# State-space mixer: scratch in memory relaid, a Toeplitz table, store slots, modulation tiles, slots for squares

**Profiler page.** One profiled execution on the slowest core, in us unless ns is written; L12 is line 12 of the kernel. 1 busy time (PEld: TensorE's weight loads), 2 busy tenths in 40 slices (PEclk: granted clock), 3 DMA queues, 4 the chain that ended last, 5 costly groups with the idle time before them and its releaser, 6 DMA issues.

```text
span 2631.3 us, 34925 instructions; the slowest of 8 cores (2600.3 to 2631.3 us)
## 1 busy us (share of the span) xinstructions
PE 2388.0 (91%) x11465; PEld 1079.2 (41%) x11465; DVE 1326.5 (50%) x2519; ACT 952.5 (36%) x1431; POOL 185.0 (7%) x354
## 2 busy tenths in 40 slices
PE   1899999996787999999999999898998888989997
PEld 0344444442232444444444444343443333434446
DVE  4695236427876833553261134477365762435114
ACT  2445123315334531441161135344376453332111
POOL 0000100010000000000100000000000000001100
PEclk9999999997987999999999999899999999989999
DMA  8655676671322777777764457766567554448532
GB/s 244 158 137 107 136 145 148 129 133 25 57 41 46 147 150 143 138 146 143 138 103 74 69 81 169 165 125 117 105 147 187 105 101 92 69 89 175 104 61 74
DMA packets 151041, 310.48 MB, mean 118 GB/s; under 512 B 64576, under 2 KB 67008, under 8 KB 150864
## 3 DMA queue, kind: packets, MB, share of 16 engines
q0 software_dynamic: 50400, 161.67, 40.1%
q1 hardware_dynamic: 100464, 146.58, 18.4%
HBM read 439.64 MB, written 30.20 MB: 179 GB/s over the span
## 4 chain that ended last, share of the span: by engine, by line
PE 76%; DVE 10%; DMA 4%; issue 4%; SPq 3%; ACT 2%; DVEq 0%; ACTq 0%
PE ps L379 76%; SPq L419 3%; DVE xT_sb L395 2%; DVE HB L395 2%; DVE Ureg L395 1%; DVE Yreg L400 1%; DVE Yreg L395 1%; DMA xT_sb<-xT 1%; DMA HB<-Kd_scr 1%; DVE Ureg L400 1%; DMA Ud_scr<-Yreg 1%; DMA HA<-Kd_scr 1%; DVE consts L853 1%; ACT L390 1%; ACT sqt L390 0%
## 5 line engine op out<-in xcount | busy, mean ns | idle before, releaser
L379 PE MATMUL ps<-HA,ring 128*128 128x512 bf16 x3584 | 825.3, 387 | 30.6 <-ACT Yreg L390 8.2
L379 PE MATMUL ps<-HB,ring 128*128 128x512 bf16 x3072 | 689.8, 384 | 0.0
L379 PE MATMUL ps<-Ureg,ring 128*128 128x512 bf16 x2720 | 625.9, 384 | 21.1 <-DVE Ureg L395 17.6
L379 PEld LDWEIGHTS ps<-HA,ring 128*128 128x128 bf16 x3584 | 350.4, 99 | 465.6 <-issue 75.6
L395 DVE TENSOR_TENSOR Ureg<-ps,Ureg 128x512 bf16<-128x512 f32 (+1 forms) x384 | 264.6, 689 | 521.3 <-PE ps L379 456.3
L390 ACT ACTIVATE Ureg<-ps 128x512 bf16<-128x512 f32 (+1 forms) x416 | 246.0, 596 | 717.1 <-PE ps L379 666.2
L379 PEld LDWEIGHTS ps<-HB,ring 128*128 128x128 bf16 x3072 | 301.9, 99 | 367.6 <-issue 23.9
L379 PEld LDWEIGHTS ps<-Ureg,ring 128*128 128x128 bf16 x2720 | 265.4, 98 | 347.6 <-issue 39.4
L390 ACT ACTIVATE Yreg<-ps 128x512 f32<-128x512 f32 (+2 forms) x200 | 115.6, 579 | 598.3 <-PE ps L379 571.3
L395 DVE TENSOR_TENSOR sqt<-ps,Yreg 128x512 bf16<-128x512 f32 (+1 forms) x168 | 111.5, 665 | 434.5 <-ACT Yreg L390 412.6
L379 PE MATMUL ps<-sqt,consts 128*128 128x512 bf16 (+1 forms) x392 | 157.9, 408 | 100.8 <-ACT sqt L390 98.7
(11 more groups left out here) (92 smaller groups left out, 1054.2 us busy)
## 6 DMA issues: line engine op xcount, KB each, us to landing
ring<-win_r POOLq DMA_DIRECT2D x176, 512.0 KB, 6.3
ring<-ada_r SPq DMA_DIRECT2D x128, 512.0 KB, 4.8
ring<-wout_r POOLq DMA_DIRECT2D x112, 352.0 KB, 5.1
xT_sb<-xT SPq DMA_DIRECT2D x32, 256.0 KB, 9.2
Xs_scr<-xT_sb SPq DMA_DIRECT2D x16, 512.0 KB, 7.2
ring<-glu_r POOLq DMA_DIRECT2D x16, 512.0 KB, 5.6
xT_sb<-Xs_scr SPq DMA_DIRECT2D x16, 512.0 KB, 5.5
outT<-xT_sb SPq DMA_DIRECT2D x24, 256.0 KB, 8.2
```

Of the source, the lines that this page charges most:

```text
L379: P.op("pe", lambda e: e.matmul(o.ap, l.ap, r.ap, start=start, stop=stop), reads=keys(l, r), writes=keys(o), cost=max(0.8 * l.n, r.n / 2.4 ...
```

**Old kernel.**

| what | value |
|---|---|
| time, median of 3 runs | 2622.36 us (2619.11 to 2842.42) |
| the profiled execution's own time | 2632.87 us |
| its span, slowest core | 2631.3 us (cores from 2600.3 to 2631.3) |
| TensorE / VectorE / ScalarE busy | 91% / 50% / 36% |
| hardware queue (SyncE issues) | 100464 packets, 146.58 MB, 18.4% of 16 engines |
| software queue (weights, GpSimd issues) | 50400 packets, 161.67 MB, 40.1% |
| packets under 512 B | 64576 of 151041 |
| tile of the Toeplitz table from `Kd_scr`, 64 KB each | 64 issues, 4.1 us (half 0) and 7.1 us (half 1) to landing |
| `Cd_scr`, 512 KB in one issue | 8 issues, 6.6 us and 7.7 us |
| `Ud_scr` stores, 256 KB each | 16 issues, 9.1 us (half 0) and 6.5 us (half 1) |
| `Yd_scr` reload, 256 KB each | 16 issues, 5.0 us |

**Task.**

```python
def sublayer(x, fn, mod_k, g_pre, g_post, res_weight):
    shift, scale, gate = mod_k[:, 0, None, :], mod_k[:, 1, None, :], mod_k[:, 2, None, :]
    h = rmsnorm(x, g_pre) * (1.0 + scale) + shift
    y = rmsnorm(fn(h), g_post)
    return x + res_weight * gate * y

def swiglu(h, w_in, w_out):                       # hidden width 2816
    a, b = jnp.split(h @ w_in, 2, axis=-1)
    return (jax.nn.silu(a) * b) @ w_out

def s5_mixer(u, ...):                             # u = h @ ssm_w_in, 64 groups of 16 channels
    lam_bar = jnp.exp(lam * dt)                   # 64 complex states per group
    b_bar = ((lam_bar - 1.0) / lam)[..., None] * bmat
    bu = jnp.einsum('gpn,bsgn->bsgp', b_bar, ug)
    _, states = lax.associative_scan(combine, (a_seq, bu), axis=1)
    y = jnp.einsum('gnp,bsgp->bsgn', cmat, states).real.reshape(bsz, s_len, SSM_WIDTH)
    y = y + d_skip * uf
    g = jax.nn.gelu(y)
    a, b = jnp.split(g @ w_glu, 2, axis=-1)
    return a * jax.nn.sigmoid(b)
```

**Patch.** The projection's weight columns and the GLU's weight rows are permuted on the host so that a scratch row holds one (group, position, channel) line of 128 chunks. Input, output and Toeplitz tile of a block then move in one transfer each; the Toeplitz tiles are expanded once, in the set-up, into a table `Td`. `ssm_in` stores from 8 slots (half 0) and 5 slots (half 1) in place of 2. `pre_norm` writes its squares into a part of `rstd`. The loops `wout` of sublayers 2 and 3 feed modulation tiles, so that fewer are left for the stretch of the mixer. The scheduler's cost of a SyncE issue becomes 400 ns in place of 60.

```diff
-    Ud = [nc.dram_tensor("Ud_scr%d" % p, [1024, 1024], BF16, kind="Internal").ap() for p in range(2)]
-    Yd = [nc.dram_tensor("Yd_scr%d" % p, [1024, 1024], BF16, kind="Internal").ap() for p in range(2)]
+    Ud = [nc.dram_tensor("Ud_scr%d" % p, [8192, 128], BF16, kind="Internal").ap() for p in range(2)]
+    Yd = [nc.dram_tensor("Yd_scr%d" % p, [8192, 128], BF16, kind="Internal").ap() for p in range(2)]
+    Td = nc.dram_tensor("Td_scr", [128, 8192], BF16, kind="Internal").ap()
...
-                 chan=chan, batch=batch, cost=530.0 if q == "pool" else 60.0, nbytes=nbytes, cls=cls, tgt=tgt, after=after)
+                 chan=chan, batch=batch, cost=530.0 if q == "pool" else 400.0, nbytes=nbytes, cls=cls, tgt=tgt, after=after)
...
             for nn in range(2):
                 for k in range(8):
-                    q = sq_slot()
+                    q = RS.b(6144 + (k % 2) * 1024, [[1, 512]])
                     act(q, x_at(k, p * HS + nn * 512), AF.Square)
                     mm(PS(6 + nn), ones, q, start=(k == 0), stop=(k == 7), cls=-1)
...
+            kv = Kd.rearrange("n (g e) -> n g e", e=240)
+            tv = Td.rearrange("p (g c) -> p g c", c=128)
+            bt = bat()
+            for j in range(8):
+                dma("sp", tv[j * 16:(j + 1) * 16], kv[:, :, (7 - j) * 16:(7 - j) * 16 + 128], "s5t", bt, 524288, cls=2,
+                    reads=[("Kd", 0, 64 * GRAN)], writes=[("Td", j * GRAN, (j + 1) * GRAN)])
...
         def ssm_in(p):
-            R, base = (Y, 0) if p == 0 else (U, 32768)
+            R, base, slots = (Y, 0, 8) if p == 0 else (U, 32768, 5)
+            uv = Ud[p].rearrange("(m j q) c -> m q j c", j=8, q=128)
             for mt in range(8):
                 if mt % 2 == 0:
                     slot = ring_load(d_ssmin[mt // 2], 2048)
-                us = base + (mt % 2) * 2048
+                us = base + (mt % slots) * 2048
...
-                dma("sp", Ud[p][mt * 128:(mt + 1) * 128, :], R.b(us, [[1, 1024]]), ("ud", mt % 2), bat(), 262144,
+                dma("sp", uv[mt], R.b(us, [[128, 8], [1, 128]]), ("ud", mt), bat(), 262144,
...
-                b = bat()
-                for j in range(8):
-                    dma("sp", X.b(o_u8 + (blk % 2) * 4096, [[128, 16], [1, 128]], j * 16, 16), uv[:, blk * 16:(blk + 1) * 16, j, :],
-                        ("u8", blk % 2), b, 65536, reads=[("Ud%d" % p, blk * 2 * GRAN, (blk + 1) * 2 * GRAN)])
+                dma("sp", X.b(o_u8 + (blk % 2) * 4096, [[1024, 2], [1, 1024]]), uv[:, blk * 2:(blk + 1) * 2, :],
+                    ("u8", blk % 2), bat(), 524288, reads=[("Ud%d" % p, blk * 2 * GRAN, (blk + 1) * 2 * GRAN)])
...
-                b = bat()
-                for j in range(8):
-                    dma("sp", HT.b(o_T, [[128, 16], [1, 128]], j * 16, 16), kv[:, blk * 16:(blk + 1) * 16, (7 - j) * 16:(7 - j) * 16 + 128],
-                        "tt", b, 65536, reads=[("Kd", blk * 16 * GRAN, (blk + 1) * 16 * GRAN)])
+                dma("sp", HT.b(o_T, [[1, 2048]]), Td[:, blk * 2048:(blk + 1) * 2048], "tt", bat(), 524288, reads=[("Td", 0, 8 * GRAN)])
...
-                b = bat()
-                for j in range(8):
-                    dma("sp", yv[:, blk * 16:(blk + 1) * 16, j, :], X.b(ys, [[128, 16], [1, 128]], j * 16, 16), ("yd", blk % 2), b, 65536,
-                        writes=[("Yd%d" % p, blk * 2 * GRAN, (blk * 2 + 2) * GRAN)])
+                dma("sp", yv[:, blk * 2:(blk + 1) * 2, :], X.b(ys, [[1024, 2], [1, 1024]]), ("yd", blk % 2), bat(), 524288,
+                    writes=[("Yd%d" % p, blk * 2 * GRAN, (blk * 2 + 2) * GRAN)])
...
         def load_g(p):
+            gv = Yd[p].rearrange("(m j q) c -> m q j c", j=8, q=128)
             for k in range(8):
-                dma("sp", H[0].b(k * 2048, [[1, 1024]]), Yd[p][k * 128:(k + 1) * 128, :], ("g", k), bat(), 262144,
+                dma("sp", H[0].b(k * 2048, [[128, 8], [1, 128]]), gv[k], ("g", k), bat(), 262144,
...
-        wout(2, 0, 0.0)
+        wout(2, 0, 0.6)
...
-        wout(2, 1, 0.0)
+        wout(2, 1, 0.6)
...
-        wout(3, 0, 0.0)
+        wout(3, 0, 0.6)
```

More of the change, by code:

```diff
@@ L958, in s5 @@
             HT = H[p]
-            kv = Kd.rearrange("n (g e) -> n g e", e=240)
-            uv = Ud[p].rearrange("(g n) (j c) -> n g j c", n=16, j=8)
-            yv = Yd[p].rearrange("(g n) (j c) -> n g j c", n=16, j=8)
+            uv = Ud[p].rearrange("(m p g) c -> p m (g c)", p=128, g=8)
+            yv = Yd[p].rearrange("(m p g) c -> p m (g c)", p=128, g=8)
             u8 = lambda blk, gl: X.b(o_u8 + (blk % 2) * 4096 + gl * 256, [[1, 128]])
@@ L1186, in prep_shared @@
     out["ident_c"] = np.eye(128, dtype=f)
-    out["ssmin_r"] = np.ascontiguousarray(np.asarray(inp["ssm_w_in"], f)[0].reshape(8, 128, 4, 256).transpose(2, 1, 0, 3)).reshape(4, 128, 2048)
-    wg = np.asarray(inp["ssm_w_glu"], f)[0].reshape(8, 128, 2, 8, 128)
+    wi = np.asarray(inp["ssm_w_in"], f)[0].reshape(1024, 8, 8, 16).transpose(0, 1, 3, 2).reshape(8, 128, 4, 256)
+    out["ssmin_r"] = np.ascontiguousarray(wi.transpose(2, 1, 0, 3)).reshape(4, 128, 2048)
+    wg = np.asarray(inp["ssm_w_glu"], f)[0].reshape(8, 8, 16, 2048).transpose(0, 2, 1, 3).reshape(8, 128, 2, 8, 128)
     out["glu_r"] = np.ascontiguousarray(wg.transpose(3, 1, 0, 2, 4)).reshape(8, 128, 2048)
```

**Outcome.** The edit saved 2.5% of the run time.

The kernel after takes 0.9753 of the time before, 95% interval 0.9729 to 0.9777: a median of 2558.85 us against 2622.95 us, or 65 us less by the ratio. It is faster, by 2.5%. The ratios leave out executions in which one die or both ran at a lower clock and took some per cent longer (one of the four of each kernel here, 2842.42 and 2888.39 us). The profiled executions differ by more than the ratio, 2631.3 to 2557.3 us of span on core 0, since the one before was above its median; the traces are therefore used for where the time went, and the ratios for how much.

The account below looks back on a forecast made before the run. TensorE was taken to bound the kernel (91% of the span). Store slots 8, transfer waits 32, clock 11 and squares 5, less 10 lost, gave 46 us: 2576 us, between 2552 and 2612.

Parts of the forecast that it names:

- The larger chance, 0.53: Whole kernel: chance that the time changes by within 2%, beside 0.42 for faster by over 2% and 0.05 for slower.
- The squares: Own slots for the squares: a quarter of 19.4 us was to be won, 5 us.
- The transfers: State-space stretches: three quarters of 42 us of transfer waits gone, 32 us, and half of the clock loss, 11 us.
- The 8 us for the store slots: Input projection, where two store slots fill up: more slots were to end a TensorE wait of 8.2 us.
- The 10 us against: Projection's store and output's reload in 256-byte pieces, plus the new table's pass through memory in the set-up: 10 us lost.
- The modulation tiles, forecast at nothing: Moved modulation tiles ride on VectorE under matmuls, worth nothing by themselves.
- The feared way to the other side: Built order shifts, waits move to the 256-byte reload, table's 8192 pieces delay first weights: 2640 us; slower had chance 0.05.

**Why the prediction was right in direction, and where its sum was wrong.**

The main cause of the 65 us is a pair of independent gains behind 1600 us of the span. Putting the scratch layout and the single transfers alone into the kernel before gave 0.9874 of its time (33 us). Giving `pre_norm` its own slots for squares alone gave 0.9920 (21 us), and taking those slots away from the kernel after cost 24 us. 33 and 21 to 24 are 54 to 57 of the 65 us. The other parts, each undone by itself in the kernel after, gave nothing that can be measured: the scheduler's issue cost at 60 ns 0.9776, two store slots 0.9731, the modulation tiles left beside the mixer 0.9755, against 0.9753. The 8 to 11 us that stay over are inside the intervals of the ratios, and the cores explain most of them. The metric is the slowest of eight cores. By the median over all cores in the executions that the ratios use, the kernel before takes 2609.7 us, the kernel after 2549.4, the layout alone 2576.0 and the own slots alone 2584.0: 60.3 us in all, of which the two gains are 33.7 + 25.7 = 59.4. In the profiled executions, the time from the first half's first projection store to the second half's is 311 to 327 us before, by core, and 293 to 300 after, so the slowest core won more there than the median one.

- **Forecast 46 us, measured 65.** The time lay inside the range, and the direction was right, but the sum came out low, by one term above all. The larger chance, 0.53, lay on a change within 2%, and the change was 2.5%.
- **The squares were mis-sized: 5 us forecast, 21 to 24 measured.** The forecast took a quarter of TensorE's 19.4 us of waits on ScalarE's squares. That step failed twice. First, 13.6 of those us lie in one stretch of 22 us, behind the second half's `glu` (the mixer's gating matmuls) and the first 88 matmuls of the last sublayer's `wout` (the network's second projection), and there the whole stretch hangs on one thing. `wout` had filled its four PSUM banks (the memory that matmuls write to) and could not write the squares that free them, because the two slots for squares were taken by a norm that stands earlier in the program. The row names the producer TensorE happened to wait for, ScalarE's square; what was missing was other work, held back by a buffer it shared with the norm. Second, the waits are only the idle part: the 18 matmuls in that stretch ran at a granted clock of 0.57, and took 9.5 us. With own slots, TensorE does 103 matmuls in 22 us there, at a clock of 1.00.
- **The transfers were sized about right, in part by luck.** Waits for tile, input and output of 42 us and a clock of 0.94 and 0.90 were to give 32 + 11 us, less 10 lost elsewhere: 33 us. The layout alone gave 33 us (27 to 39). But the terms by themselves were not met. In the kernel after the waits for tile and input fell from 34.6 to 4.8 us and the wait for the output did not fall (7.4 to 7.8 us), together 29.4 us for the forecast's 32. The clock of the two mixer stretches rose to 0.99 and 0.98, and the same matmuls there are busy for 16.4 us less, for the forecast's 11. That is 46 us on the cores that were traced, the slowest of an execution above the median and of one at it, against 33 by the ratio; how much of the difference is that choice of core, and how much was lost elsewhere, is not shown. As the trace reads, the output's wait stays because the last block's store and its reload have to land one after the other, and all that TensorE has left there are `glu` matmuls that need the reload.
- **The 8 us for the store slots did not come from the slots.** The wait was real, but with two slots in the kernel after it is 3.0 us and the time is the same. SyncE's list runs in order, and the store, its data ready, stood for 4.3 us behind eight loads that took 5.52 us to issue; as one load they take 0.36 us. The single transfers took most of this wait away: with the layout alone, and two slots, it was 4.2 us.
- **The 10 us against did not show as such.** The first half's 256 KB projection store, now in 256-byte pieces, landed in a median of 7.6 us (9.1 before), the second half's in 6.8 (6.5 before), and the reload in 5.2 us (5.0 before):

```profile
HA<-Yd_scr SPq DMA_DIRECT2D x16, 256.0 KB, 5.2
...
Ud_scr<-Yreg SPq DMA_DIRECT2D x8, 256.0 KB, 7.6
HA<-Td_scr SPq DMA_DIRECT2D x4, 512.0 KB, 8.1
...
Ud_scr<-Ureg SPq DMA_DIRECT2D x8, 256.0 KB, 6.8
HB<-Td_scr SPq DMA_DIRECT2D x4, 512.0 KB, 7.9
```

  The table's pass through memory takes 8 transfers, issued between 239 and 255 us, and TensorE's waits before 1600 us are no longer than they were (148.5 us in all, 150.7 before). The Trainium skill (DMA: Bandwidth & Descriptors, Specifications) gives 512 bytes as the least transfer for full rate; no run here changed the piece size alone, so what 256-byte pieces cost stays open.
- **The modulation tiles, forecast at nothing, were worth nothing.** Left beside the mixer they gave the same ratio.
- **The feared way to the other side**, a worse order from the new issue cost, was not seen: with the scheduler's old cost of 60 ns the kernel takes the same time (0.9776 against 0.9753, the intervals overlap), and its waits for tile and input are 0.6 us.

The clock belongs to both gains. Where `wout` stands still, the norm's reductions are issued at first one each 1.9 us, and from the third on each takes 0.58 us where it took 0.38, with the mean granted clock at 0.57 from 2299 to 2321 us, nearer to the lower of its two levels (1.2 GHz, 0.5) than to the upper (2.4 GHz, 1.0). The Trainium skill (TensorE: Matmul & The Clock Gate, Part 1) lists 1.2 and 2.4 GHz as the two states one sees, set by how busy the engine has been; the trace agrees, as four of `wout`'s matmuls right after that stretch took 1.87 us together (0.47 each) where 34 in a row before it took 7.50 (0.22 each).

**What to carry to other kernels.**

When TensorE waits on a cheap step in a row of single small matmuls, ask which other matmuls could run there and which buffer keeps them away; a two-slot scratch shared by a norm and a network's evacuation (the copies and squares that empty its PSUM banks) ties their order together, and the wait row names only the producer of the moment. Count what a stretch loses by matmuls done per microsecond against an undisturbed stretch, not by the wait rows alone, since the matmuls that run at the lower clock count as busy. Where one queue issues everything in order, a block of eight small issues delays whatever stands behind it, so take the issues away before adding buffers.

**What was not expected of the hardware.**

The single 512 KB load of the Toeplitz tile takes longer from issue to landing than one of the eight small ones did: 8.1 and 7.9 us, the medians of the two halves, against 4.1 and 7.1 us for each of the 64 KB loads. The waits for it fell from 28.4 to 4.8 us all the same. Counted from the first issue to the last landing, the whole tile took a median of 10.8 us before (7.6 to 16.1) and takes 8.1 us now (5.6 to 13.9). In the four blocks where the next block's input load stands right ahead of the tile in SyncE's queue, the time from the first issue of the input to the tile's landing fell from 13.2 to 15.6 us to 7.2 to 9.5 us. As these rows read, most of that is time to issue: fourteen issues fewer of some 0.45 us each.
